# Prompt attention: values products of two heads in one of 256 columns, and half of a copy on VectorE in odd rounds

### Which function is being tuned?

```python
s = jnp.einsum('...qkgd,...skd->...kgqs', qg, k, preferred_element_type=jnp.float32)
s = s * (hd ** -0.5) + rel_bias(dist, rel_table)
s = jnp.where(mask, s, -jnp.inf)
m = jnp.maximum(jnp.max(s, axis=-1, keepdims=True), sink)
p = jnp.exp(s - m)
den = jnp.sum(p, axis=-1, keepdims=True) + jnp.exp(sink - m)
o = jnp.einsum('...kgqs,...skd->...qkgd', (p / den).astype(v.dtype), v)
```

### What does the change do?

Two independent edits of the rounds. The values products of the two heads that share a key/value head (i = 0, 1) become one matmul of 256 columns, so 4 matmuls (8 instructions) for 8 (16). In odd rounds with a full band of 256 keys ("split rounds", 14 of 36), ScalarE copies bank 4 alone, and VectorE copies bank 5; the next transposes and the values wait for both. VectorE's copy of round n-3 is issued behind the reductions of round n+1.

```diff
+        pT_half = sem("pT_half")
...
+        def split_round(n):
+
+            return n % 2 == 1 and n % TILES >= 2
+
+        def split_rounds(n):
+
+            return sum(split_round(j) for j in range(n))
...
             pe.wait_ge(prob_ready, n + 1)
             if n >= 1:
                 pe.wait_ge(pT_ready, n)
+            if split_rounds(n) >= 1:
+                pe.wait_ge(pT_half, split_rounds(n))
...
             pe.wait_ge(pT_ready, n + 1)
-            for i in range(2):
-                for part, (t, nk) in enumerate(((pt, npk), (b - 1 if b else None, nq))):
-                    for par in range(2):
-                        cols = slice((2 * gp + par) * HD, (2 * gp + par) * HD + HD)
-                        o = ps[HD * par:HD * par + HD, 6 + n % 2, BLK * i:BLK * i + nq]
-                        v = v_tok[:, t, cols] if t is not None else v_meta[:, cols]
-                        if nk:
-                            last = nc.tensor.matmul(o, v, probT_of(n)[0:nk, 2 * par + i, part, 0:nq],
-                                                    start=part == 0 or npk == 0, stop=part == 1)
+            if split_rounds(n + 1) >= 1:
+                pe.wait_ge(pT_half, split_rounds(n + 1))
+            for part, (t, nk) in enumerate(((pt, npk), (b - 1 if b else None, nq))):
+                for par in range(2):
+                    cols = slice((2 * gp + par) * HD, (2 * gp + par) * HD + HD)
+                    o = ps[HD * par:HD * par + HD, 6 + n % 2, 0:2 * BLK].rearrange("p (i s) -> p i s", i=2)[:, :, 0:nq]
+                    v = v_tok[:, t, cols] if t is not None else v_meta[:, cols]
+                    if nk:
+                        last = nc.tensor.matmul(o, v, probT_of(n)[0:nk, 2 * par:2 * par + 2, part, 0:nq],
+                                                start=part == 0 or npk == 0, stop=part == 1)
...
             src = ps[:, 4:6, :].rearrange("p b (i c s) -> p (b i) c s", i=2, c=2)
-            if npk == BLK:
+            if split_round(n):
+                nc.scalar.activation(probT_of(n)[:, 0:2, :, :], src[:, 0:2, :, :], ACT.Copy).then_inc(pT_ready, 1)
+            elif npk == BLK:
                 nc.scalar.activation(probT_of(n), src, ACT.Copy).then_inc(pT_ready, 1)
...
+        def att_pT_dve(dve, n):
+            if not split_round(n):
+                return
+            dve.wait_ge(t_done, n + 1)
+            if n >= 3:
+                dve.wait_ge(pv_done, n - 2)
+            src = ps[:, 5, :].rearrange("p (i c s) -> p i c s", i=2, c=2)
+            nc.vector.tensor_copy(probT_of(n)[:, 2:4, :, :], src).then_inc(pT_half, 1)
...
                 if n < NG:
                     att_softmax_dve(dve, n + 1)
+                if 6 <= n < NG + LAG:
+                    att_pT_dve(dve, n - 3)
                 if n >= 6:
                     att_o_dve(dve, n - 5)
```

### What does the profiler show before the change?

One profiled execution on the slowest core, in us unless ns is written; L12 is line 12 of the kernel. 1 busy time (PEld: TensorE's weight loads), 2 busy tenths in 40 slices (PEclk: granted clock), 3 DMA queues, 4 the chain that ended last, 5 costly groups with the idle time before them and its releaser, 6 DMA issues.

```text
span 2293.2 us, 40541 instructions
## 1 busy us (share of the span) xinstructions
PE 2274.2 (99%) x15789; PEld 2230.6 (97%) x15789; DVE 1326.3 (58%) x2081; ACT 788.9 (34%) x1608; POOL 499.6 (22%) x547
## 2 busy tenths in 40 slices
PE   8999999999999999999999999999999999999999
PEld 8997799999999999999999998899999999999999
DVE  6447734567667567574723324655756756757743
ACT  6458822423323323223410014523332332332312
POOL 1006600323323223220000003211331322322300
PEclk9999999999999999999999999999999999999999
DMA  8613030111111111121231126441111111111122
GB/s 228 87 38 99 12 104 1 56 48 46 46 55 46 46 55 37 55 66 54 97 76 38 37 81 180 142 153 36 47 47 56 42 50 55 37 55 55 37 65 76
DMA packets 181510, 151.33 MB, mean 66 GB/s; under 512 B 34862, under 2 KB 171018, under 8 KB 181245
## 3 DMA queue, kind: packets, MB, share of 16 engines
q1 hardware_dynamic: 178460, 137.06, 20.8%
q0 software_dynamic: 2720, 12.56, 1.8%
q10 hardware_dynamic: 224, 0.23, 0.0%
HBM read 126.76 MB, written 24.53 MB: 66 GB/s over the span
## 4 chain that ended last, share of the span: by engine, by line
PE 96%; ACT 2%; DVE 1%; issue 0%; POOL 0%; DMA 0%; DVEq 0%; POOLq 0%
PE ps L2064 19%; PE ps L2067 19%; PE ps L2063 19%; PE ps L341 8%; PE ps L345 8%; PE ps L342 8%; PE ps L357 3%; PE ps L364 2%; ACT prob L1213 1%; PE ps L645 1%; PE ps L1108 1%; PE ps L1132 1%; PE ps L2693 1%; PE ps L1531 1%; PE ps L1532 1%; PE ps L2674 1%
## 5 line engine op out<-in xcount | busy, mean ns | idle before, releaser
L2064 PE MATMUL ps<-h_lo,ring_hi 128*128 128x352 f32 (+2 forms) x1440 | 467.0, 325 | 0.0
L2063 PE MATMUL ps<-h_hi,ring_hi 128*128 128x352 f32 (+2 forms) x1440 | 466.7, 325 | 0.0
L2063 PE MATMUL ps<-f_hi,ring_hi 128*128 128x268 f32 (+1 forms) x1568 | 416.2, 285 | 0.0
L2064 PE MATMUL ps<-f_lo,ring_hi 128*128 128x268 f32 (+1 forms) x1568 | 416.0, 285 | 0.0
L1868 DVE TENSOR_TENSOR x<-x,ps 128x536 f32<-128x536 f32 (+1 forms) x392 | 278.0, 709 | 169.8 <-PE ps L2067 167.0
L2067 PE MATMUL ps<-f_hi,ring_lo 128*128 128x268 f32 (+1 forms) x1568 | 319.3, 285 | 0.0
L2067 PE MATMUL ps<-h_hi,ring_lo 128*128 128x352 f32 (+2 forms) x1440 | 313.2, 326 | 0.0
L2063 PEld LDWEIGHTS ps<-f_hi,ring_hi 128*128 128x128 f32 x1568 | 295.3, 188 | 0.0
L2064 PEld LDWEIGHTS ps<-f_lo,ring_hi 128*128 128x128 f32 x1568 | 295.3, 188 | 0.0
L2063 PEld LDWEIGHTS ps<-h_hi,ring_hi 128*128 128x128 f32 x1440 | 271.6, 189 | 0.0
L2064 PEld LDWEIGHTS ps<-h_lo,ring_hi 128*128 128x128 f32 x1440 | 271.3, 188 | 0.0
(11 more groups left out here) (383 smaller groups left out, 3526.3 us busy)
## 6 DMA issues: line engine op xcount, KB each, us to landing
ring_raw<-in_mlp_w_up SPq DMA_DIRECT2D x60, 512.0 KB, 4.1
ring_raw<-in_mlp_w_down SPq DMA_DIRECT2D x56, 512.0 KB, 3.4
raw<-in_mlstm_w_in SPq DMA_DIRECT2D x12, 1024.0 KB, 5.5
x<-scratch_x SPq DMA_DIRECT2D x8, 537.0 KB, 6.0
scratch_x<-x POOLq DMA_DIRECT2D x1, 4296.0 KB, 12.1
x<-scratch_x SPq DMA_DIRECT2D x8, 528.0 KB, 4.6
x_tok<-in_x_prompt SPq DMA_DIRECT2D x8, 512.0 KB, 7.8
raw<-in_attn_w_qkv SPq DMA_DIRECT2D x16, 256.0 KB, 6.5
```

The lines of the kernel that those rows point to most:

```text
L2063: nc.tensor.matmul(o, wh, hi[:, c], start=start, stop=False, skip_group_check=chained)
L2064: nc.tensor.matmul(o, wh, lo[:, c], start=False, stop=False, skip_group_check=chained)
```

### What were the times without the change?

| | before |
|---|---|
| Measured | 2294.73 us |
| Profiled execution, span | 2293.2 us |
| TensorE busy in the span | 2274.2 us (99%) |
| VectorE busy | 1326.3 us (58%) |
| ScalarE busy | 788.9 us (34%) |
| GpSimd busy | 499.6 us (22%) |
| 8 transposes and 16 values instructions of a round (trace) | 1.02 us each |
| First and last transposes (lines 1108) | 177.1 and 284.9 us |

### Did it help?

Change in run time: +0.48%.

The kernel after took 2306.54 us (median of 5 runs, 2305.05 to 2307.04), against 2294.73 us before (5 runs, 2293.72 to 2297.42): 11.8 us more, a ratio of 1.0048 with a 95% interval of 1.0038 to 1.0059. The forecast was 2299.0 us, in a range up to 2302.5.

A forecast was written before the change was run, and what follows sets the result against it. ScalarE, TensorE and VectorE were taken to keep nearly the same pace, 5.93 us a pair. A wait loop adding 5.7 to 6.2 us, less savings elsewhere, gave net +4.2 us on 2294.73 us: 2299.0 us, range 2294.5 to 2302.5.

The forecast's parts named there:

- What bounds the rounds: Attention rounds: ScalarE, TensorE and VectorE keep nearly the same pace, and a pair of rounds takes 5.93 us.
- A gain of 0.1 us a round from the merged values: TensorE's values products: 8 instructions of 256 columns instead of 16 of 128 save about 0.1 us a round.
- VectorE becomes the fullest engine at 6.06 us a pair: VectorE in the attention rounds: the added copy of 0.68 us takes its pair from 5.38 to 6.06 us, over 5.93.
- The loop of 6.37 us a pair of rounds: Transposes, one round's scores, VectorE's reductions and reciprocal, its copy, hand-overs: 6.37 us, 0.44 us more a pair.
- 13 or 14 pairs, net +4.2 us: Whole attention stage: 5.7 to 6.2 us lost over 13 or 14 pairs, less savings elsewhere, net about +4.2 us.

### Why was the prediction wrong?

**The main cause.** The loss of 11.8 us (2294.73 to 2306.54) comes from where VectorE's new copy stands in VectorE's queue: behind a second round of reductions, while TensorE's next transposes wait for it. With the same copy moved ahead of those reductions, and all else as in the change, the kernel took 2294.30 us, a ratio of 0.9995 (0.9985 to 1.0004) to the kernel before, which took 2294.97 us on that chip. TensorE's waits for the copy sum to 13.0 us in ten places in the trace of the change, and to 2.7 us with the copy moved. The prediction had this cause, but put a net 4.2 us on it, where 11.8 us were measured.

**What bounds the rounds: right in kind.** The prediction said that TensorE, ScalarE and VectorE keep nearly the same pace, at 5.93 us a pair of rounds; the full pairs from round 12 to 14 and from 30 to 32 took 5.87 us. So a wait in the middle of a round could hardly be made up: 9.4 us more of idle TensorE and 2.7 us more of busy time add up to the 12.05 us by which the stage grew.

**A gain of 0.1 us a round from the merged values: wrong.** The prediction took it from the scores, also 8 instructions of 256 columns, in 0.87 to 0.97 us. The values of two rounds took 1.90 us as 32 instructions and 1.88 us as 16. With the merged values alone, and no round split, the kernel took 2294.42 us, a ratio of 0.9995 (0.9985 to 1.0005). The Trainium skill, TensorE: Matmul & The Clock Gate, section "Step-by-step: what each phase is for", says that a matmul streams its moving operand one column a cycle, so that the columns set the throughput; the trace agrees, with 1.90 against 1.88 us for the same number of columns.

**VectorE becomes the fullest engine at 6.06 us a pair: of no weight.** The prediction added up durations (5.38 + 0.68 us), but VectorE's instructions overlap: the one behind a copy of 0.68 us starts 0.59 to 0.61 us after the copy's start, the one behind a reciprocal of 0.17 to 0.18 us 0.09 us after its start. With the copy moved ahead of the reductions, VectorE was busy for 5.50 us of a full pair of 5.89 us. Eleven equally long copies that nobody waited for left the time at 2295.25 us, a ratio of 1.000 (0.9991 to 1.0010).

**The loop of 6.37 us a pair of rounds: the right mechanism, and the step that was mis-sized.** The prediction followed one way back to VectorE: copy, transposes, one round's scores, two rounds of reductions, copy. Two waits in the way of the second reductions were overlooked, and both make longer ways round. VectorE's reciprocal stands ahead of those reductions and waits for ScalarE's exponentials, which stand behind ScalarE's copy of the even round, which waits for the delayed transposes: 7.00 us at full clock (copy 0.61, transposes 1.10, ScalarE's copy and exponentials 3.1, GpSimd's sum and the reciprocal 0.4, reductions 1.7, hand-overs), read where added transposes kept the clock up, and 7.07 us in the trace of the split rounds alone. And the reductions write a buffer that the transposes of an earlier round must have read, and these stand behind the scores of both rounds: 6.7 us, seen at 6.68 us with the reciprocal moved out of the way. So at full clock a full pair lost 1.1 us and not 0.44 us.

**"13 or 14 pairs, net +4.2 us": wrong in both factors.** The loss wasn't even. The two pairs from round 10 to 12 and from 28 to 30, next to the small rounds of the meta tokens, lost 1.4 and 1.6 us at full clock: they had been the shorter ones, 5.6 us before, as they have less work for TensorE, but the loop still took 7.06 and 7.24 us. The pair from 20 to 22 lost 1.8 us, also at full clock; there 2.7 us of GpSimd's one-time work on other buffers and a scaling of 1.89 us stand in the chain ahead of the reductions, and TensorE waited 2.70 us for the copy. The one-time work stood there before too, and why this pair lost more than a full one isn't shown. Of the others some lost 0.7 to 1.1 us at full clock, and some 0.2 us or nothing: pairs with one-time work in them, which had taken 5.9 to 6.9 us before, and pairs that hold a round of the meta tokens. Up to round 4 the stage lost 1.6 us.

**A term was missing: the clock.** The prediction put it at nothing. In the profiled execution the granted clock fell to half, from 2.4 to 1.2 GHz, at the end of an idle stretch of TensorE of 1.82 us, and again some 1.2 us after one of 2.00 us had ended. Stretches of the trace of the change, each idle one and the one behind it; columns: stretch and its length in us, busy us of TensorE, its weight loads, VectorE, ScalarE and GpSimd with the number of instructions, granted clock, DMA share, GB/s:

```profile
216.30:218.10 1.80, 0.00 (x1) 0.01 (x1) 1.77 (x8) 1.50 (x7) 1.64 (x3) 0.92 0.04 11
218.10:222.50 4.40, 4.38 (x24) 3.46 (x24) 1.75 (x7) 2.40 (x8) 2.02 (x2) 0.65 0.01 4
...
276.00:278.00 2.00, 0.08 (x2) 0.00 (x0) 2.00 (x10) 1.73 (x9) 1.84 (x3) 1.00 0.01 4
278.00:282.70 4.70, 4.62 (x25) 3.36 (x25) 2.67 (x14) 3.08 (x10) 2.25 (x4) 0.64 0.00 0
```

Scores of two rounds took 3.59 us instead of 1.93 in the second. With TensorE kept at work on transposes that nobody needs in these waits, the falls didn't come and the two pairs took 7.01 and 7.00 us instead of 8.08 and 8.28. That is 2.4 us of the 12.05 in the profiled execution; in the medians it is less, 10.3 us over the kernel before instead of 11.8, from different chips and with overlapping intervals. With the split rounds alone the clock didn't fall at the first of the two places, and that pair took 7.07 us without any added transposes. How much the clock has of the 11.8 us in a typical run stays open; the two readings are 1.5 and 2.4 us. Neither holds what an earlier fall, near 180 us, has in the first 1.6 us, as every kernel with the late copy had that fall too. The waits make the rest.

**What is not settled.** That ScalarE's exponentials bind the loop in a full pair is read from the chain of waits of two kernels. The attempt to take them out, by moving the reciprocal behind the reductions, gave one pair of 6.68 us but brought GpSimd's scaling in and had the clock low for longer, and the whole was slower, 2312.42 us, or 16.1 us over the kernel before on its chip instead of 11.8; so it doesn't show the size by itself.

### What carries over to other kernels?

When work moves to another engine, its place in that engine's queue can count for more than its length: ask what stands ahead of it, and what on the tight engine waits for it. Follow every wait on the way round the loop and take the longest; a reciprocal of 0.18 us can carry 3 us of another engine with it. Of matmuls with the same number of columns, fewer instructions save nothing where the columns already follow each other without a gap.

### What did the runs show of the hardware?

The clock's fall isn't a function of the idle time alone. It fell with 1.82 and 2.00 us of idle time in the change, and not with 2.70 us in the same execution; with the split rounds alone it fell at that very place, with 2.30 us of idle time. Before the first full transposes TensorE was idle for 2.24 or 2.25 us in all kernels; the clock then fell in the profiled executions of the change, of the split alone, the copy ahead of the reductions, the load without the wait, the waits filled with transposes and the moved reciprocal, but neither before nor with the merged values alone. The Trainium skill, TensorE: Matmul & The Clock Gate, section "What's actually happening", says that the clock is gated by recent activity and that the moment of its changes is variable from run to run; this case agrees, as far as one trace of each kernel can tell, with a fall after the same 2.25 us of idle time in some kernels and none in others. Runs of one kernel differ as well: of 26 runs of the kernel before, the 8 slowest (2295.88 to 2297.31 us) had a mean granted clock of 0.998, and 17 of the 18 others had 0.999.

In the change the fall near 180 us cost 1.5 us (the scores of two rounds took 3.54 us), and round 4 started its transposes 1.4 us later than before, after a wait of 1.20 us for VectorE's copy. In the kernel with the early copy the same fall was made up by round 4, which started at 190.75 us, against 190.93 us before. So a fall by itself need not cost anything at the end; how much it adds where the copy is late no run separates.
